# Compression stage of a two-layer decode kernel: page tiles turned by VectorE instead of TensorE, pages fetched by three queues

## The chip, the cores and the metric

The kernel runs on one core of a Trainium2 chip. The metric is the device time in microseconds of that core for one whole execution, from the first to the last instruction and what the runtime puts around them. Lower is better. The engines are TensorE (PE, with PEld for its weight loads), VectorE (DVE), ScalarE (ACT), GpSimd (POOL) and SyncE (SP); an engine name with a q (SPq, POOLq) is the sequencer that issues its DMAs.

## The reference, cut to what matters

The program is one step of a two-layer decoder for a prompt of 1024 tokens and eight sequences with a past of 8192 tokens each. The part that is changed is the compression of keys and values in the even layer. It runs for keys and values, on the prompt and on every page of the eight pasts:

```python
CMP_LEN, CMP_STRIDE, CMP_HID = 32, 16, 128
def gather_pages(pool, page_table):
    g = pool[page_table]
    return g.reshape((g.shape[0], g.shape[1] * g.shape[2]) + g.shape[3:])

def nsa_compress(rows, pe, w1, w2):
    B, L, G, D = rows.shape
    r = CMP_LEN // CMP_STRIDE
    n_chunk = L // CMP_STRIDE
    n_cmp = n_chunk - r + 1
    ch = rows[:, :n_chunk * CMP_STRIDE].reshape(B, n_chunk, CMP_STRIDE, G, D)
    blk = jnp.concatenate([ch[:, j:j + n_cmp] for j in range(r)], axis=2)
    blk = blk + pe[:, None, :].astype(blk.dtype)
    flat = jnp.swapaxes(blk, 2, 3).reshape(B, n_cmp, G, CMP_LEN * D)
    return jax.nn.silu(flat @ w1) @ w2
```

Every window of 32 tokens (two chunks of 16) of each of two key-value groups is a row of 2048 numbers, which a hidden layer of 128 and an output layer of 64 reduce to one row. All data is 32-bit float. A page holds 128 tokens; of each token's 512 numbers the compression reads the first 256 (keys and values, two groups, 64 each), which is 1 KB.

## The kernel before, in words

The program runs its stages one after the other with a barrier between them: projection of the even layer, compression, prompt attention, attention of the sequences, output, and the same for the odd layer. The function `compress` is one stage. In it the work is cut into 17 units: one for the prompt, then two for each of eight sequences. A unit of a sequence is 32 pages in four rounds of eight. Each unit has two layers, x = 2u for keys and x = 2u + 1 for values; there are 34 layers.

The pages of a round lie in one of six slots of the buffer `pairs` (`SLOTS`). SyncE fetches the even rounds, GpSimd the odd ones, eight DMAs of a page each, with the page numbers read from the page table into registers just ahead (`load`, L1445 and L1449). A slot is fetched again when its round has been turned.

TensorE turns each 128 x 128 piece of a round with the identity (`turn`, L1512), since the hidden layer needs the 64 numbers of a head on the partitions. The results lie in PSUM, and VectorE and ScalarE copy one half each to `xT` (`copy_turned`, L1429). VectorE then takes the differences of even and odd chunks into `xd` (L1578, L1584, L1585). TensorE multiplies `xT` and `xd` by the weights (24 products of a layer, L1544; each is two passes, so the trace has 48 rows). VectorE joins (L1599) and, after ScalarE's tanh (L1669), activates (L1608); TensorE does the output layer (`out_layer`, L1522); VectorE copies it to `res` (`leave`, L1617), and SyncE stores it (L1458, L1460).

Each engine's order is written out by hand. On TensorE the four turns of the next unit stand between the products of a layer, at the products 2, 8, 14 and 20. On VectorE a layer's iteration is: join, even difference, activate, copies, odd difference, copies, leave, copies.

Of the kernel before, what the change touches and what calls it, by code (L numbers as in the profile page):

```python
# [7 lines left out]
F32 = mybir.dt.float32  # L8
ALU = mybir.AluOpType
# [57 lines left out]
def constants():  # L67
# [486 lines left out]
class Gates:  # L554
# [9 lines left out]
    def __init__(self, nc, E, name, sb, sem, junk):  # L564
# [7 lines left out]
        self.table = sb("table", [128, self.NP], mybir.dt.int32)  # L572
        self.after, self.after2 = sb("after", [128, 128]), sb("after2", [128, 128])
# [43 lines left out]
    def tensor(self, pe, job):  # L617
# [7 lines left out]
        if w >= self.NP:  # L625
            if job == self.LOGS + 5:
# [5 lines left out]
                nc.tensor.matmul(E.PS[:, 256:384], E.ones[:], rows, start=True, stop=True)  # L632
# [124 lines left out]
class BiasRows:  # L757
# [14 lines left out]
    def gpsimd(self, pool):  # L772
# [9 lines left out]
        kind(1)  # L782
        at = 0
# [58 lines left out]
    def first(self, dve):  # L842
        self.nc.vector.memset(self.cmp_b[:, :, 63:120], NEG)
# [522 lines left out]
def early_loads(sp, E):  # L1366
    for k in range(2):
        for f in range(2):
            sp.dma_start(E.early_w[:, k, f], E.cmp_w1[0, k, 1024 * f:1024 * f + 1024].rearrange("(c p) h -> p c h", p=128)).then_inc(E.early_w_in, 16)
    sp.dma_start(E.early_pe[:], E.cmp_pe[0].rearrange("k (c l) d -> (k c) (l d)", l=2)).then_inc(E.early_pe_in, 16)  # L1370
    sp.dma_start(E.early_w2[:], E.cmp_w2[0].rearrange("k h d -> h k d")).then_inc(E.early_w2_in, 16)


def compress(nc, E, name):
# [4 lines left out]
    SLOTS = 6  # L1379

# [6 lines left out]
    n_dma = [4 if units[u][0] is None else 8 for u, q in source]  # L1387
    landed = lambda n: 16 * sum(n_dma[x] for x in range(n + 1) if x % SLOTS == n % SLOTS)
    turn_no = lambda u, kv, q: 2 * first_group[u] + kv * units[u][2] + q
    all_turns = lambda x: turn_no(x // 2, x % 2, units[x // 2][2])  # L1390
# [3 lines left out]
    pages_of = E.cache_nsa[0].rearrange("n p x g d -> n p (x g d)")  # L1394
    with ExitStack() as s:
# [16 lines left out]
        (ready, setup, turned, hidden, tanh_ok, x_ok, silu, out_mm, made, junk, zeroed, diff_ok, both_mm, both_ok, pb_ok) = map(sem, (  # L1412
            "ready", "setup", "turned", "hidden", "tanh_ok", "x_ok", "silu", "out_mm", "made", "junk", "zeroed",
            "diff_ok", "both_mm", "both_ok", "pb_ok"))
        copied = [sem(f"copied{l}") for l in range(2)]
        p_in = [sem(f"p_in{x}") for x in range(SLOTS)]
# [3 lines left out]
        def t_bank(k, l):  # L1420
            return 1024 * (k % 2) + 512 * l

        def copy_turned(eng, u, q, kv, l):
            k = turn_no(u, kv, q)
            eng.wait_ge(turned, k + 1)
            for g in range(2):
                dst = xT[64 * l:64 * l + 64, u % 2, kv, g, :, :, 32 * q:32 * q + 32].rearrange("p e l n -> p l e n")
                x = PS[64 * g:64 * g + 64, t_bank(k, l):t_bank(k, l) + 512].rearrange("p (n e l) -> p l e n", e=2, l=8)
                last = nc.vector.tensor_copy(dst, x) if l else nc.scalar.activation(dst, x, ACT.Copy)  # L1429
            last.then_inc(copied[l], 1)  # L1430

        def load(eng, n):

            u, q = source[n]
            b, h = units[u][0], units[u][1]
            x = n % SLOTS
            if n >= SLOTS:
                v, r = source[n - SLOTS]
                eng.wait_ge(turned, turn_no(v, 1, r) + 1)
            if b is None:  # L1440
                for i in range(4):
                    eng.dma_start(pairs[:, x, i], E.HE[256 * i:256 * i + 256, KCMP:KCMP + 256].rearrange("(p l) w -> p l w", l=2)).then_inc(p_in[x], 16)
            else:
                at = 32 * h + 8 * q
                _, pages = nc.values_load_multi_w_load_instructions(E.page_table[b:b + 1, at:at + 8], engines=(eng.engine,),  # L1445
                                                                    min_val=0, max_val=N_POOL - 1,
                                                                    skip_runtime_bounds_check_because="the page table names pages of the pool")
                for i in range(8):
                    eng.dma_start(pairs[64 * (i % 2):64 * (i % 2) + 64, x, i // 2],  # L1449
                                  pages_of[ds(pages[i], 1), :, 0:256].rearrange("x (p l) w -> (x p) l w", l=2)).then_inc(p_in[x], 16)  # L1450

        def store(eng, u):
            b, h, _, n = units[u]
            for kv in range(2):
                eng.wait_ge(made, 2 * u + kv + 1)
# [1715 lines left out]
```

## Time and profile before

| What | Value |
|---|---|
| Median of three runs | 3228.6 us (3217.34 to 3232.48) |
| Span of the profiled execution | 3220.8 us |
| Median of the runs less that span | 7.8 us |
| PE busy in the whole span | 2828.0 us (88%) |
| DVE, ACT, POOL busy in the whole span | 54%, 30%, 19% |
| Compression stage, from the barrier to its last store | 494.5 to 1008.4 us, 513.9 us |
| PE, DVE, ACT busy in it | 497.1, 392.8, 194.1 us |

The profiled execution's own time is not listed apart from its span, so the span is set beside the median of the runs. Shares over the whole span say little of a stage: each stage has another limit, and the stage that the change touches is read by itself, from the barrier ahead of it at 494.5 us to its last store at 1008.4 us.

### The profile page before, as it was taken

How to read it: one execution, taken by the hardware profiler on the slowest of the kernel's cores; microseconds unless marked ns; L12 is line 12 of the kernel's file. 1: busy time of each engine (PE TensorE's matmuls, PEld its weight loads, DVE VectorE, ACT ScalarE, POOL GpSimd, SP SyncE). 2: the span in 40 equal slices, each digit the busy share in tenths (PEclk: the TensorE clock that was granted, in tenths of full speed). 3: DMA queues.
4: the chain of work that ended last, by engine and by line, in shares of the span. 5: the costliest groups of instructions: out<-in, count | busy, mean ns of one | idle time of the engine just before them, and what ended most of it. 6: DMA issues, size and time to landing. Idle time of an engine off the chain costs nothing. (4 is left out here: it accounts for less than half of the span.)

```text
span 3220.8 us, 61576 instructions
## 1 busy us (share of the span) xinstructions
PE 2828.0 (88%) x21549; PEld 1884.6 (59%) x21549; DVE 1737.9 (54%) x4397; ACT 981.0 (30%) x2342; POOL 604.2 (19%) x965
## 2 busy tenths in 40 slices
PE   7899997999997899986778768899888869999877
PEld 3344457999996566654445534666456646666633
DVE  3433236887874666553445565543376645555523
ACT  1000003343433666651123311000155523444311
POOL 0000003233220000001166442000111113333100
PEclk9999998999998999986878978999899979999989
DMA  4455587665552322335599774443323039999552
GB/s 165 160 199 189 185 297 172 152 160 147 141 143 59 97 75 78 80 83 180 212 297 312 229 244 144 150 152 112 92 63 86 28 105 370 353 363 352 207 224 79
DMA packets 335775, 558.52 MB, mean 173 GB/s; under 512 B 71712, under 2 KB 220264, under 8 KB 331885
## 3 DMA queue, kind: packets, MB, share of 16 engines
q1 hardware_dynamic: 252572, 343.66, 34.6%
q0 software_dynamic: 55024, 176.16, 17.4%
q10 hardware_dynamic: 27876, 34.76, 3.1%
q8 instruction: 178, 2.92, 0.4%
q14 instruction: 125, 1.02, 0.1%
HBM read 492.66 MB, written 118.25 MB: 190 GB/s over the span
## 5 line engine op out<-in xcount | busy, mean ns | idle before, releaser
L1429 ACT ACTIVATE cmp_xT<-PS 64x512 f32<-64x512 f32 x260 | 153.9, 592 | 651.9 <-PE PS L1512 650.4
L1544 PE MATMUL PS<-cmp_xd,early 128*128 128x256 f32 (+1 forms) x1088 | 259.8, 379 | 0.0
L1429 DVE COPY cmp_xT<-PS 64x512 f32<-64x512 f32 x260 | 179.2, 689 | 56.7 <-PE PS L1512 51.9
L1544 PEld LDWEIGHTS PS<-cmp_xd,early 128*128 128x128 f32 x1088 | 196.4, 195 | 20.3
L1449 POOL DMA_DIRECT2D cmp_pairs<-in_cache_nsa x256 | 151.5, 599 | 298.4 <-issue 285.7
L2225 POOL DMA_DIRECT2D s_fox_kv<-in_cache_fox x256 | 137.7, 538 | 258.4 <-PE PS L2509 209.3
L1231 DVE CUSTOM_DVE_ANT_0 pa_S<-PS,pa_tb 128x128 f32<-128x128 f32 (+3 forms) x352 | 134.4, 420 | 83.6 <-PE PS L1105 39.8
L1327 ACT ACTIVATE pa_S<-pa_S,pa_st 128x63 f32<-128x63 f32 (+8 forms) x288 | 155.9, 545 | 30.4 <-DVE pa_st L1254 30.1
L2225 POOL DMA_DIRECT2D s_sel_kv<-in_cache_nsa x256 | 137.6, 537 | 84.9 <-issue 66.5
L1512 PE MATMUL PS<-ident,cmp_pairs 128*128 128x128 f32 x1040 | 140.0, 280 | 12.6 <-DMA cmp_pairs<-HE 6.5
L2474 PE MATMUL PS<-ident,s_fox_kv 128*128 128x128 f32 x1024 | 138.7, 279 | 8.4 <-DMA s_fox_kv<-in_cache_fox 5.4
L1512 PEld LDWEIGHTS PS<-ident,cmp_pairs 128*128 128x128 f32 x1040 | 125.9, 145 | 25.2 <-issue 13.1
L2424 DVE COPY s_fox_kT<-PS 128x512 f32<-128x512 f32 x128 | 88.4, 691 | 90.7 <-PE PS L2474 90.7
L2474 PEld LDWEIGHTS PS<-ident,s_fox_kv 128*128 128x128 f32 x1024 | 114.5, 142 | 35.9 <-issue 35.8
L2424 ACT ACTIVATE s_fox_kT<-PS 128x512 f32<-128x512 f32 x128 | 76.2, 596 | 191.3 <-PE PS L2474 191.3
L1544 PE MATMUL PS<-cmp_xT,cmp_w_sum 128*128 128x256 f32 (+1 forms) x544 | 126.7, 377 | 0.0
L1123 PE MATMUL PS<-ident,pa_S 128*128 128x128 f32 x668 | 105.2, 285 | 16.0 <-DVE pa_pT L1262 9.2
L3019 PE MATMUL PS<-out_o_w,out_o_mT 128*128 128x512 f32 x256 | 114.3, 605 | 1.7 <-ACT out_o_mT L2819 1.7
L1123 PE MATMUL PS<-ident,fox_S 128*128 128x128 f32 x576 | 89.5, 292 | 28.6 <-DVE fox_pT L1262 21.6
L2474 PE MATMUL PS<-ident,s_sel_kv 128*128 128x128 f32 x512 | 77.8, 294 | 38.9 <-DMA s_sel_kv<-in_cache_nsa 36.3
L503 PE MATMUL PS<-even_wa,even_xT 128*128 128x512 f32 (+1 forms) x256 | 110.1, 573 | 0.0
L503 PE MATMUL PS<-even_wt,even_front 128*128 128x512 f32 (+1 forms) x256 | 108.9, 568 | 0.0
(539 smaller groups left out, 5648.9 us busy)
## 6 DMA issues: line engine op xcount, KB each, us to landing
s_fox_kv<-in_cache_fox POOLq DMA_DIRECT2D x256, 256.0 KB, 6.9
s_fox_kv<-in_cache_fox SPq DMA_DIRECT2D x256, 256.0 KB, 7.9
cmp_pairs<-in_cache_nsa SPq DMA_DIRECT2D x256, 128.0 KB, 4.1
cmp_pairs<-in_cache_nsa POOLq DMA_DIRECT2D x256, 128.0 KB, 4.2
s_sel_kv<-in_cache_nsa POOLq DMA_DIRECT2D x256, 128.0 KB, 5.1
s_sel_kv<-in_cache_nsa SPq DMA_DIRECT2D x256, 128.0 KB, 5.2
out_dil_sample<-in_cache_dil_w SPq DMA_DIRECT2D x8, 4088.0 KB
HE<-even_o ACTq DMA_DIRECT2D x56, 256.0 KB, 2.1
```

What stands on the lines that cost most here:

```text
L503: last = nc.tensor.matmul(bank(k, 128)[:, 0:n], rows_[:, kk], w[:, kk, 0:n], start=(kk == 0), stop=(kk == KH - 1))
L1123: last = nc.tensor.transpose(t_at(g, kw, 128 * x, 128 * x + 128), S[:, i % 4, h, j * kw:j * kw + kw], E.ident[:])
L1231: V.tensor_tensor_reduce(out=to, in0=ps, in1=bias_, scale=1.0, scalar=-3.0e38, op0=ALU.add, op1=ALU.max, accum_out=m_)
L1327: nc.scalar.activation(x, x, ACT.Exp, bias=st[:, i % 4, h:h + 1], accum_out=ms[:, p % 2, n, h, 1:2] if turned_rows[p] else o[:, p % 2, n, ...
L1429: last = nc.vector.tensor_copy(dst, x) if l else nc.scalar.activation(dst, x, ACT.Copy)
L1449: eng.dma_start(pairs[64 * (i % 2):64 * (i % 2) + 64, x, i // 2], pages_of[ds(pages[i], 1), :, 0:256].rearrange("x (p l) w -> (x p) l w", ...
L1512: last = nc.tensor.transpose(PS[:, at:at + 128], pairs[:, n % SLOTS, i, l, kv * 128:kv * 128 + 128], E.ident[:])
L1544: last = nc.tensor.matmul(dst, weight, src, start=(l == 0), stop=(l == 7))
L2225: eng.dma_start(kv[:, n % US, i % PG, :], pages_of[ds(pages[i], 1), :, column:column + 2 * W].rearrange("x p w -> (x p) w")).then_inc(kv_i ...
L2424: last = nc.vector.tensor_copy(dst, ps) if e else nc.scalar.activation(dst, ps, ACT.Copy)
L2474: last = nc.tensor.transpose(t_bank(n)[:, at:at + 128], kv[:, n % US, i, p * 128:p * 128 + 128], E.ident[:])
L3019: last = nc.tensor.matmul(PS[0:n, at:at + 512], mT[:, i % 2, k, 0:n], w[:, k, 512 * c:512 * c + 512], start=(k == 0), stop=(k == KT - 1))
```

## The change

The tile of a round is laid out anew. Token 4t + q of a page goes to partition 32q + t, so that a page is 128 partitions of 256 numbers, and a transposition within 32 x 32 blocks already puts what the hidden layer sums over on the partitions (token modulo 4, and 32 of a head's 64 numbers). The weights are loaded in the order that fits. One VectorE instruction turns a whole round from `pairs` to `xT`; TensorE's transpositions, the PSUM tiles between and the copies of both engines go.

Pages 0 to 4 of each round are fetched by GpSimd, one gather each, whose 128 row numbers stand in a column of `early_rows`; that table is made once in the projection stage (two DMAs on GpSimd's queue and one VectorE instruction). Pages 5 and 6 are fetched by SyncE and page 7 by ScalarE, with four DMAs of 32 partitions each, because the partitions of a page are no longer in the order of its tokens. The page numbers are read into registers once in a unit. The copy of the result (`leave`) and its stores move to ScalarE.

Outside the stage: the constants `halves` and `group_of` are loaded no more, `ones` moves to the odd layer's gates and is filled by VectorE, `c_all` is allocated later, and the weights come in 16 DMAs instead of four.

```diff
+    BY_POOL, BY_SP, BY_ACT = (0, 1, 2, 3, 4), (5, 6), (7,)
-        pairs = sb("pairs", [128, SLOTS, 4, 2, 256])
-        xT = sb("xT", [128, 2, 2, 2, 2, 8, 128])
+        pairs = sb("pairs", [128, SLOTS, 8, 256])
+        xT = sb("xT", [128, 2, 8, 8, 128])
...
+        def load_by_register(eng, n, mine, pages):
+
+            u, r = source[n]
             x = n % SLOTS
             if n >= SLOTS:
+                eng.wait_ge(turned, n - SLOTS + 1)
+            for i, y in enumerate(mine):
+                for q in range(4):
+                    eng.dma_start(pairs[32 * q:32 * q + 32, x, y], tokens_of[ds(pages[len(mine) * r + i], 1), q, :, 0:256].rearrange("x t w -> (x t) w")).then_inc(p_in[x], 16)
...
             @block.gpsimd
             def _(pool):
-                for n in range(1, len(source), 2):
-                    load(pool, n)
+                for n in range(1, len(source)):
...
+                    if n >= SLOTS:
+                        pool.wait_ge(turned, n - SLOTS + 1)
+                    for y in BY_POOL:
+                        at = N_PAGES * b + 32 * h + 8 * r + y
+                        nc.gpsimd.indirect_dma_start(pairs[:, x, y], None, halves_of, bass.IndirectOffsetOnAxis(E.early_rows[:, at:at + 1], 0)).then_inc(gathered[x], 16)
...
+                def turn(u, q):
+
+                    if q < rounds_of(u):
+                        n = first_group[u] + q
+                        hold(gathered[n % SLOTS], landed(n_gather, n))
+                        dve.wait_ge(p_in[n % SLOTS], landed(n_direct, n))
+                        dst = xT[:, u % 2, :, :, 32 * q:32 * q + 32].rearrange("p b c (y i) -> p y b i c", i=4)
+                        V.transpose(dst, pairs[:, n % SLOTS]).then_inc(turned, 1)
...
                 for x in range(NX):
                     u, kv = x // 2, x % 2
                     if x:
                         join(x - 1)
+                    if kv:
+                        turn(u + 1, 2)
+                    if x:
+                        activate(x - 1)
+                    if kv:
+                        turn(u + 1, 3)
                     if x + 1 < NX:
                         even_differences(x + 1)
-                    if x:
-                        activate(x - 1)
-                    copies(u + 1, kv, 0)
-                    if x + 1 < NX:
                         odd_differences(x + 1)
-                    copies(u + 1, kv, 1)
-                    if x:
-                        leave(x - 1)
-                    copies(u + 1, kv, 2)
-                    copies(u + 1, kv, 3)
+                    if not kv:
+                        turn(u + 1, 0)
+                        turn(u + 1, 1)
```

On VectorE, in the middle of the stage, one layer before reads as follows; a unit is two such layers, and L1429 is the copy of turned pieces.

```order
L1599 TENSOR_TENSOR cmp_xb<-PS,cmp_both 128x512
L1578 TENSOR_TENSOR cmp_xd<-cmp_xT 128x2048
L1608 SCALAR_TENSOR_TENSOR cmp_hid<-cmp_th,cmp_xb 128x512
L1429 COPY cmp_xT<-PS 64x8x2x32 x2
L1585 TENSOR_TENSOR cmp_xd<-cmp_xT 128x16x127
L1429 COPY cmp_xT<-PS 64x8x2x32 x2
L1617 COPY cmp_res<-PS 128x256
L1429 COPY cmp_xT<-PS 64x8x2x32 x4
```

A whole unit of the changed kernel on VectorE, from the first join to the turns of the next unit's first two rounds:

```order
L1594 TENSOR_TENSOR cmp_xb<-PS,cmp_both 128x512
L1565 STREAM_TRANSPOSE cmp_xT<-cmp_pairs 128x8x8x4x8
L1603 SCALAR_TENSOR_TENSOR cmp_hid<-cmp_th,cmp_xb 128x512
L1565 STREAM_TRANSPOSE cmp_xT<-cmp_pairs 128x8x8x4x8
L1572 TENSOR_TENSOR cmp_xd<-cmp_xT 128x2048
L1580 TENSOR_TENSOR cmp_xd<-cmp_xT 128x16x127
L1594 TENSOR_TENSOR cmp_xb<-PS,cmp_both 128x512
L1603 SCALAR_TENSOR_TENSOR cmp_hid<-cmp_th,cmp_xb 128x512
L1572 TENSOR_TENSOR cmp_xd<-cmp_xT 128x2048
L1580 TENSOR_TENSOR cmp_xd<-cmp_xT 128x16x127
L1565 STREAM_TRANSPOSE cmp_xT<-cmp_pairs 128x8x8x4x8 x2
```

Sixteen copies and two copies of results in a unit have gone, four transpositions have come, and the even and the odd difference of a layer now stand back to back.

On GpSimd, in the same place, a round before begins with the page numbers, and then goes on with one register move and one DMA for each of its eight pages:

```order
L1445 TENSOR_LOAD in_page_table_ptr
L1445 REGISTER_ALU
L1445 TENSOR_LOAD in_page_table
L1449 ISA
L1449 DMA cmp_pairs<-in_cache_nsa 64x2x256
```

In the changed kernel GpSimd's whole stage is this, where each row with `early_rows` is a gather of one page and 315 stands for 63 rounds of five:

```order
L1491 DMA cmp_pairs<-in_cache_nsa,early_rows 128x256 x5
L1493 MEMSET cmp_zero 8x128
L1496 DMA kc_s<-cmp_zero 8x128
L1496 DMA vc_s<-cmp_zero 8x128
L1491 DMA cmp_pairs<-in_cache_nsa,early_rows 128x256 x315
```

GpSimd had half of the rounds and now has a part of every round, and its queue holds nothing between the gathers but the wait for a slot.

## Rows read from the trace of the kernel before

**Rows 1.** Windows, most of the stage: engine busy us (instructions), granted clock, DMA share, GB/s.

```profile
527.00:1008.00 481.00, 475.80 (x2847) 429.04 (x2846) 379.04 (x435) 186.97 (x333) 137.21 (x232) 1.00 0.57 136
```

**Rows 2.** Timeline of PE, one layer: start us, us, engine, line, what, count.

```profile
714.90 1.46 PE L1544 MATMUL PS<-cmp_xT,cmp_w_sum 128*128 128x256 f32 x6
...
729.65 1.46 PE L1544 MATMUL PS<-cmp_xT,cmp_w_sum 128*128 128x256 f32 x6
```

**Rows 3.** Timeline of PE at the stage's end, a layer without turns.

```profile
987.42 1.00 PE L1522 MATMUL PS<-early_w,cmp_hid 128*128 128x64 f32 x8
...
998.68 1.00 PE L1522 MATMUL PS<-early_w,cmp_hid 128*128 128x64 f32 x8
```

**Rows 4.** Groups by line in the stage: count, busy us, mean ns, idle before.

```profile
L1429 DVE COPY cmp_xT<-PS 64x512 f32<-64x512 f32 x260 | 179.2, 689 | 56.7 <-PE PS L1512 51.9
L1429 ACT ACTIVATE cmp_xT<-PS 64x512 f32<-64x512 f32 x260 | 153.9, 592 | 651.9 <-PE PS L1512 650.4
L1512 PE MATMUL PS<-ident,cmp_pairs 128*128 128x128 f32 x1040 | 140.0, 280 | 12.6 <-DMA cmp_pairs<-HE 6.5 <-DMA cmp_pairs<-in_cache_nsa 4.7 <-DVE cmp_xT L1429 1.5
```

**Rows 5.** Timeline of DVE, the parts of one layer that stay, and leave.

```profile
716.11 2.29 DVE L1578 TENSOR_TENSOR cmp_xd<-cmp_xT 128x2048 f32<-128x2048 f32 x1
718.48 0.69 DVE L1608 SCALAR_TENSOR_TENSOR cmp_hid<-cmp_th,cmp_xb 128x512 f32<-128x512 f32 x1
...
720.62 2.27 DVE L1585 TENSOR_TENSOR cmp_xd<-cmp_xT 128x2032 f32<-128x2032 f32 x1
...
725.58 0.42 DVE L1617 COPY cmp_res<-PS 128x256 f32<-128x256 f32 x1 [1.26 <-PE PS L1522]
```

**Rows 6.** Timeline of POOL in the odd layer: all four gathers of the program.

```profile
2011.84 1.43 POOL L596 DMA_INDIRECT odd_L<-in_cache_fox_logf,odd_table  x1 [2.96 <-DMA odd_table<-in_page_table]
2013.57 0.97 POOL L596 DMA_INDIRECT odd_L<-in_cache_fox_logf,odd_table  x1 [0.30 <-issue]
...
2100.38 1.02 POOL L596 DMA_INDIRECT odd_L<-in_cache_fox_logf,odd_table  x1 [0.30 <-issue]
...
2146.34 1.59 POOL L596 DMA_INDIRECT odd_L<-in_cache_fox_logf,odd_table  x1 [0.30 <-issue]
```

**Rows 7.** Timeline of DVE beside the first and the last of these gathers.

```profile
2011.07 1.28 DVE L342 SCALAR_TENSOR_TENSOR odd_front<-odd_front,odd_st 128x1024 f32<-128x1024 f32 x1
...
2145.35 1.69 DVE L371 TENSOR_TENSOR odd_wt<-odd_wt,odd_wa 128x1472 f32<-128x1472 f32 x1
...
2147.30 0.16 DVE L730 TENSOR_TENSOR odd_f<-odd_os,odd_bf 32x16 f32<-32x16 f32 x1
```

**Rows 8.** Page fetches: issue ns min/median/max; timeline rows; KB and us to landing.

```profile
L1449 SPq DMA_DIRECT2D cmp_pairs<-in_cache_nsa x256: 537/537/2992, 497.3 to 950.2; - x128
L1449 POOL DMA_DIRECT2D cmp_pairs<-in_cache_nsa x256: 598/598/652, 498.5 to 945.3; - x128
719.34 6.58 SPq L1449 DMA_DIRECT2D cmp_pairs<-in_cache_nsa  x8
498.52 3.62 POOL L1449 DMA_DIRECT2D cmp_pairs<-in_cache_nsa  x6 [2.50 <-issue]
cmp_pairs<-in_cache_nsa POOLq DMA_DIRECT2D x256, 128.0 KB, 4.2
L1442 ACTq DMA_DIRECT2D cmp_pairs<-HE x4: 621/632/639, 494.5 to 496.5; - x4
```

**Rows 9.** Timeline rows: the stage's begin, last copies, last store; one constant's load.

```profile
494.51 0.20 POOL L1488 MEMSET cmp_zero<- 8x128 f32 x1 [226.93 <-POOLq L148]
979.42 1.39 DVE L1429 COPY cmp_xT<-PS 64x512 f32<-64x512 f32 x2 [1.13 <-PE PS L1512]
1007.98 0.43 SPq L1460 DMA_DIRECT2D vc_s<-cmp_res  x1
3.37 0.47 SPq L3050 DMA_DIRECT2D halves<-const_halves  x1
```

**Rows 10.** Windows, a stretch of a later stage; columns as in rows 1.

```profile
1452.00:1510.00 58.00, 37.57 (x370) 24.08 (x371) 14.77 (x56) 2.61 (x5) 12.94 (x16) 0.50 0.50 150
```

More of the change, by code:

```diff
@@ L734, in first @@
         V.memset(self.f[:, TILES, :], 0.0)
+        V.memset(self.ones[:], 1.0)
         dve.wait_ge(self.l_in[0], 16)
@@ L1386, in compress @@
     source = [(u, q) for u in range(NU) for q in range(units[u][2])]
[L1387 to L1390, printed above, removed]
+    n_gather = [0 if units[u][0] is None else len(BY_POOL) for u, q in source]
+    n_direct = [4 if units[u][0] is None else 4 * len(BY_SP) + 4 * len(BY_ACT) for u, q in source]
+    landed = lambda v, n: 16 * sum(v[x] for x in range(n + 1) if x % SLOTS == n % SLOTS)
     ODD, EVEN = 0, 1
@@ L1416, in compress @@
-        p_in = [sem(f"p_in{x}") for x in range(SLOTS)]
+            "even_ok", "odd_ok", "both_mm", "both_ok", "pb_ok"))
+        gathered, p_in = ([sem(f"{n}{x}") for x in range(SLOTS)] for n in ("gathered", "p_in"))
         stored = [sem(f"stored{x}") for x in range(2)]
         zero_out = sem("zero_out")
[L1420 to L1430, printed above, removed]
@@ L1436, in load @@
+        def load_by_register(eng, n, mine, pages):
+            u, r = source[n]
             x = n % SLOTS
             if n >= SLOTS:
[L1438 to L1455, printed above, removed]
-                dst = ((E.kc_p, E.vc_p)[kv] if b is None else (E.kc_s, E.vc_s)[kv][b]).rearrange("(i two) w -> i two w", two=2)
-                at = 128 * h
-                eng.dma_start(dst[at:at + n, 0], res[0:n, u % 2, kv, EVEN]).then_inc(stored[u % 2], 16)
-                a = 0 if h else 1
-                eng.dma_start(dst[at - 1 + a:at - 1 + n, 1], res[a:n, u % 2, kv, ODD]).then_inc(stored[u % 2], 16)
+                eng.wait_ge(turned, n - SLOTS + 1)
@@ L1528, in hidden_layer @@
                     m = n if u else PE_AT + 1
-                    turns = {6 * q + 2: q for q in range(rounds_of(u + 1))}
-                    for l in range(2):
-                        hold(copied[l], all_turns(x))
-                    hold(made, x - 1)
+                    hold(turned, first_group[u + 1])
                     for c in range(24):
@@ L1631, in _ @@
                     for half, w in ((0, EVEN), (1, ODD)):
-                        at = 2048 + 16 * kv + 8 * half
-                        V.tensor_copy(xd[:, kv, w, :, :, PE_AT], PS[:, at:at + 8].unsqueeze(1).to_broadcast([128, 2, 8]))
-                copies(0, 0, 0)
-                copies(0, 1, 0)
+                        for f in range(2):
+                            at = 2048 + 16 * f + 8 * kv + 4 * half
+                            V.tensor_copy(xd[:, kv, w].rearrange("p (g f) c n -> p g f c n", g=2)[:, :, f, :, PE_AT], PS[:, at:at + 4].unsqueeze(1).to_broadcast([128, 2, 4]))
+                turn(0, 0)
                 even_differences(0)
@@ L1695, in _ @@
                         curve(x - 1)
-                    copies(u + 1, kv, 0)
                     if u:
                         take_both(x)
-                    for q in range(1, 4):
-                        copies(u + 1, kv, q)
+                    if x >= 2:
+                        leave(x - 2)
+                        store(x - 2)
+                    for y in range(2):
+                        load(first_group[u + 1] + 2 * kv + y + 4)
                     if not u:
@@ L1703, in _ @@
                 curve(NX - 1)
+                for x in range(NX - 2, NX):
+                    leave(x)
+                    store(x)
 def small_attentions(nc, E, name):
```

176 lines of the change are left out of this document (97 added, 79 removed).

## The prediction

> **What bounds the kernel now.** I read the stage alone, not the whole span: first the windows, then the timelines of TensorE, VectorE and GpSimd in it, then the only gathers that the program has. In the windows [rows 1] PE is busy 475.8 of 481 us at the full level of its clock (granted 1.00, 2.4 GHz), VectorE 379, ScalarE 187. So the stage is TensorE's from end to end; the other engines' waits in it are mostly waits for TensorE's turns (ScalarE's copies waited 650.4 us for them [rows 4], part of it ahead of the stage). In the timeline of PE [rows 2] the same place of two successive layers stands at 714.90 and 729.65: 14.75 us a layer, 29.5 us a unit, and 16 units make 472 of the stage's 513.9 us. At the end of the stage nothing is left to turn [rows 3], and the output layers stand at 987.42 and 998.68: 11.26 us. The difference, 3.49 us a layer, is what the turns cost TensorE.
>
> **The change part by part.**
>
> TensorE loses the 1040 transposes. Ceiling of the gain: 32 layers x 3.49 = 112 us, a unit of 22.5 us. Its products keep count and width. What comes next in line decides how much of this arrives.
>
> VectorE, per unit. Away go 16 copies of 0.689 us [rows 4] and two result copies of 0.42 [rows 5], 11.9 us. What stays is two even and two odd differences, 2 x (2.29 + 2.27) = 9.1, and two joins and two activations of 0.69, 2.8 [rows 5]. What comes is four transpositions of 2048 numbers a partition. The trace has none. The nearest row is the even difference, the same 2048 numbers from SBUF to SBUF, 2.29; I take that, 9.2 a unit. Above it, a second pass over the data would make 4.6, 18.3 a unit; below 2.29 it would gain nothing, since VectorE then isn't last. With 13 spaces of 0.08 (716.11 + 2.29 to 718.48 [rows 5]) and one tanh of 0.6 to 1 us that no other work covers, VectorE needs 21.1 + 1.8 = 22.8 us a unit, about TensorE's 22.5.
>
> ScalarE, per unit. Away go 16 copies of 0.592 [rows 4], 9.5 us. What comes is 16 page DMAs of 0.63 (the ACTq row [rows 8]), 10.1; two result copies, at most 0.59 each; four stores of 0.43 [rows 9], 1.7; one read of page numbers, 2.50 (the idle time ahead of GpSimd's round [rows 8]). With what it keeps, some 2.3, that is 18 us. Queued behind the page DMAs are the tanh and the bias row that VectorE's joins wait for; since ScalarE ends a layer's queue some 2 us before the next join, I cost that at nothing. If an issue took 0.9 us instead, that cover would be gone and each layer would lose 2 us.
>
> SyncE, per unit: 32 DMAs, half the size of the old ones in rows and four to a page. 0.537 is the median issue; a round of eight took 6.58 in the timeline, 0.82 each [rows 8]. With 2.5 for the page numbers that is 19.7 to 28.8 us; I take the lower, as the stores that stood in this queue have gone.
>
> GpSimd, per unit: 20 gathers. The program's four gathers are the only rows [rows 6]. One was clean, right behind another: 0.97 us, with 0.30 of "issue" ahead of it, though nothing kept it waiting. The third took 1.02 with the same 0.30. So the pitch is 1.27, and 20 x 1.27 = 25.4 us. Those moved 8 KB a row and these move 1 KB; the number of rows, 128, is the same, and I take the price to go by rows. Bounds: 0.97 if the 0.30 goes away in a long queue (19.4 us), and 1.55 to 1.68 with the stalls below (31 to 34). I take 1.27, the clean pair's own. GpSimd is then last: 25.4 against 22.8 and 22.5. The wait for a slot doesn't hold it, since it has six slots and is the slowest. What a page lands in was 4.2 us [rows 8], and the rounds ahead cover it.
>
> Here stands what speaks against this choice. The first gather took 1.43 us; VectorE was in an operation with two inputs in SBUF until 2011.07 + 1.28 = 2012.35, and the gather ended 0.92 later. The last took 1.59; such an operation ended at 2147.04, and the gather ended 0.89 later [rows 6, 7]. Both look as if a gather waits until such an operation ends. After that a small operation of the same kind (0.16 us, at 2147.30) ran inside the rest of the gather and was not held [rows 7], so only the gather's begin seems to need what VectorE holds. The direct DMAs of GpSimd, 598/598/652 ns in a stage full of such differences, were never held [rows 8].
> The Trainium skill, SBUF — State Buffer, section "SBUF: two separate sides", says that VectorE and GpSimd share a pair of SBUF ports as an exclusive lock, and that a VectorE operation with two SBUF inputs takes it against a GpSimd operation that reads SBUF. By that rule every gather that comes up inside a difference would wait; the two rows agree with it, and its result is the second rival below.
>
> Sum. GpSimd's part: 494.5 [rows 9] + 320 x 1.27 = 406.4, + 1.4 for the zero rows that it still writes = 902.3. Landing 4.2, transposition 2.3: 908.8. In the trace the last copies end at 980.8 and the last store at 1008.4 [rows 9], 27.6 us of products, joins and stores that stay. So the stage ends at 936.4, 72.0 us earlier. At the program's begin two constants' loads of about 0.5 go [rows 9]; the new table costs VectorE one operation of 512 columns, at most 0.7, beside a busy TensorE. I take -0.5 for both together. 3220.8 - 72.5 = 3148.3 of span; with the 7.8 us that the median stands above the span: 3156 us.
>
> **The rivals.**
>
> First, VectorE and TensorE are last. If a queue of 320 gathers runs at 0.97 and isn't held, GpSimd needs 19.4 and a unit 22.8 us: 16 x 2.6 = 42 us less, 3114 us. For it: the 0.30 may be hidden once the queue is long. Against it: the second gather already stood ready behind a first that took 1.43, and had its 0.30 all the same.
>
> Second, slower than before: the hold by VectorE's differences. They take 9.1 us of a unit. A gather comes up every 1.27 us, so the first meets a difference 0.64 after its begin on average and waits 1.64. It runs 0.9 + 0.3 when the even difference ends, the next meets the odd one 1.2 in and waits about 1.05. Two layers: 5.4, with 0.4 for the activations 5.8 us a unit, 93 us in 16 units: 3249 us. If none gets in between the even and the odd difference, which now stand back to back, a layer costs 3.9 and a unit 8.2: 131 us, 3287 us. The point from which it decides: 72.5 / 16 = 4.5 us of stall a unit, 1.1 us a difference; above it the change loses. For it: two rows of two. Against it: two rows are few, spans on GpSimd are rough, and a stalled gather may take its 0.30 along during the stall; with 0.97 as the base, 19.4 + 5.8 = 25.2 is the forecast again.
>
> Third, the transposition takes two passes: VectorE then needs 32.0 us a unit, 16 x 6.6 = 106 us above the forecast, 3262 us. Nothing in the trace shows it, and nothing excludes it.
>
> Fourth, TensorE's clock. In a stretch in which PE was busy 37.57 of 58 us the granted clock was 0.50, the lower level of 1.2 GHz [rows 10]. In the forecast PE is busy 22.5 of 25.4, and as soon as it were slow it would be busy all the time. If half of the units ran at the lower level (45 us a unit), the time would be 16/2 x 19.6 = 157 us above the forecast, 3313. I hold it for unlikely.
>
> **How the numbers follow.** Forecast, GpSimd paces at about 1.27 us a gather, stalls and all: 0.41, 3156, between 3135 and 3205 (SyncE at 0.82 an issue would give 16 x 3.4 = 54 more, 3210). First rival 0.20, 3114. Second 0.27, 3249 to 3287. Third 0.06, 3262. Fourth and others 0.06. The range leaves out the upper half of the second rival, most of the fourth and a little below the first: 3106 to 3262. Within 0.5% (16 us, about what a measurement of this kernel can tell from no change) is what a smaller stall or a slow SyncE leaves: 0.10, out of the forecast's upper end and the second rival's lower. Faster 0.62, slower 0.28.
>
> **What would show it.** Right: the stage ends near 936 us; gathers stand 1.27 us apart in a row, also while VectorE is in its differences; VectorE's transpositions take about 2.3 and wait for the gathers; PE's layers stand 12.7 us apart. First rival: gathers under 1.1 us apart, GpSimd waits for slots, layers 11.4 apart. Second: gathers of 2 us and more that end about 0.9 after a difference ends. Third: transpositions over 4 us. Fourth: a granted clock of 0.50 in the stage. The forecast is wrong in its base if the price of a gather goes by bytes and not by rows, or if the last of a round is SyncE's or ScalarE's page.

## The result and the profile after

| | Before | After |
|---|---|---|
| Median of the runs | 3229.9 us (20 runs) | 3239.2 us (20 runs, 3226.4 to 3248.1) |
| Ratio | | 1.0034, 95% interval 1.0022 to 1.0045 |
| Span of the profiled execution | 3220.8 us | 3235.4 us |
| One unit in the middle of the stage | 29.5 us | 30.4 us |

The forecast was 3156 us and faster. The change costs 9 us instead, 0.3%: inside the band of 16 us that the prediction called no change, and on its slow side, while the forecast was faster. One execution of the kernel before took 3503 us; the median leaves it without weight.

Windows of after, the stretch of [rows 1], same columns:

```profile
527.00:1008.00 481.00, 406.52 (x1795) 350.04 (x1795) 401.62 (x207) 43.24 (x113) 360.22 (x297) 0.89 0.47 138
```

PE has lost its turns (475.8 to 406.5 us busy) and ScalarE its copies, as planned. But no engine is full: the stage is no longer TensorE's, and it is no shorter either. At its end, where nothing waits, a layer is the 11.26 us of [rows 3] (timeline of PE):

```profile
992.93 1.00 PE L1513 MATMUL PS<-early_w,cmp_hid 128*128 128x64 f32 x8
...
1004.19 1.00 PE L1513 MATMUL PS<-early_w,cmp_hid 128*128 128x64 f32 x8
```

So TensorE by itself would allow the 112 us of the ceiling, and something else eats them. The page's groups for the two new operations (count, busy us, mean ns, idle before):

```profile
L1491 POOL DMA_INDIRECT cmp_pairs<-in_cache_nsa,early_rows x320 | 384.5, 1201 | 325.0 <-POOLq L147 227.7
...
L1565 DVE STREAM_TRANSPOSE cmp_xT<-cmp_pairs 128x2048 f32<-128x2048 f32 x65 | 236.8, 3677 | 56.8 <-DMA cmp_pairs<-in_cache_nsa,early_rows 51.5
```

A gather has a mean of 1.20 us, a transposition of 3.68, and VectorE stood 51.5 us waiting for gathers. The mean of the gathers hides two kinds. Timeline of POOL across the differences of two layers (start, us, what, idle before):

```profile
712.43 0.95 POOL L1491 DMA_INDIRECT cmp_pairs<-in_cache_nsa,early_rows  x1 [0.30 <-issue]
713.68 2.49 POOL L1491 DMA_INDIRECT cmp_pairs<-in_cache_nsa,early_rows  x1 [0.30 <-issue]
716.48 1.88 POOL L1491 DMA_INDIRECT cmp_pairs<-in_cache_nsa,early_rows  x1 [0.31 <-issue]
718.66 0.95 POOL L1491 DMA_INDIRECT cmp_pairs<-in_cache_nsa,early_rows  x1 [0.30 <-issue]
719.91 2.91 POOL L1491 DMA_INDIRECT cmp_pairs<-in_cache_nsa,early_rows  x1 [0.30 <-issue]
723.13 1.88 POOL L1491 DMA_INDIRECT cmp_pairs<-in_cache_nsa,early_rows  x1 [0.30 <-issue]
725.31 0.95 POOL L1491 DMA_INDIRECT cmp_pairs<-in_cache_nsa,early_rows  x1 [0.30 <-issue]
```

and of DVE, with the same even difference ten units apart at the ends:

```profile
652.02 2.29 DVE L1572 TENSOR_TENSOR cmp_xd<-cmp_xT 128x2048 f32<-128x2048 f32 x1
...
713.06 2.29 DVE L1572 TENSOR_TENSOR cmp_xd<-cmp_xT 128x2048 f32<-128x2048 f32 x1
715.27 2.27 DVE L1580 TENSOR_TENSOR cmp_xd<-cmp_xT 128x2032 f32<-128x2032 f32 x1
...
719.72 2.29 DVE L1572 TENSOR_TENSOR cmp_xd<-cmp_xT 128x2048 f32<-128x2048 f32 x1
721.92 2.27 DVE L1580 TENSOR_TENSOR cmp_xd<-cmp_xT 128x2032 f32<-128x2032 f32 x1
724.11 7.28 DVE L1565 STREAM_TRANSPOSE cmp_xT<-cmp_pairs 128x2048 f32<-128x2048 f32 x2
...
955.65 2.29 DVE L1572 TENSOR_TENSOR cmp_xd<-cmp_xT 128x2048 f32<-128x2048 f32 x1
```

Read the two side by side. The gather of 713.68 comes up inside the even difference (to 715.35) and ends at 716.17, 0.82 after it. The next comes up at 716.48 inside the odd one (to 717.54) and ends 0.82 after that. The same twice more at 719.91 and 723.13. From 500 us on 62 gathers of the stage took over 1.1 us, and 60 of them end 0.81 to 0.83 after the end of a difference. Beside transpositions (from 724.11) a gather takes its 0.95. The four held ones lose 1.54 + 0.93 + 1.96 + 0.93 = 5.4 us a unit; over the stage it is 384.5 - 320 x 0.947 = 81 us, 5.1 a unit. (955.65 - 652.02) / 10 = 30.36 us a unit is then 20 x (0.95 + 0.30) = 25.0 and the holds. The 0.30 stands ahead of a held gather as well.

The opposite doesn't happen: the even difference at 713.06 begins inside the gather of 712.43 and takes its 2.29 all the same. The Trainium skill, SBUF — State Buffer, section "SBUF: two separate sides", describes an exclusive lock that such a VectorE operation takes against a GpSimd operation that reads SBUF, and that blocks the loser whole; the trace agrees for the gathers (0.95 becomes 1.88 to 2.91), not for the differences, which no gather delays here.

Two theories were put to the test. **A**: GpSimd, with its holds, paces the stage, and VectorE comes next. **B**: VectorE with its transposition of 3.68 us paces it, and the held gathers only hang beside.

### The profile page after: what moved, and what is told of

The parts are those of the page before. It is cut to its first block and busy times, and to the rows that moved or that the text cites. A ratio compares the mean times of both kernels' runs of the same rounds, so it can differ in the third digit from the quotient of the medians.

```text
span 3235.4 us, 59729 instructions
## 1 busy us (share of the span) xinstructions
PE 2771.9 (86%) x20509; PEld 1815.5 (56%) x20509; DVE 1770.2 (55%) x4174; ACT 834.2 (26%) x2116; POOL 838.2 (26%) x1030
## 5 line engine op out<-in xcount | busy, mean ns | idle before, releaser
L1491 POOL DMA_INDIRECT cmp_pairs<-in_cache_nsa,early_rows x320 | 384.5, 1201 | 325.0 <-POOLq L147 227.7
L1534 PE MATMUL PS<-cmp_xd,early 128*128 128x256 f32 (+1 forms) x1088 | 273.5, 412 | 0.0
L1565 DVE STREAM_TRANSPOSE cmp_xT<-cmp_pairs 128x2048 f32<-128x2048 f32 x65 | 236.8, 3677 | 56.8 <-DMA cmp_pairs<-in_cache_nsa,early_rows 51.5
L1534 PEld LDWEIGHTS PS<-cmp_xd,early 128*128 128x128 f32 x1088 | 225.6, 217 | 32.1 <-issue 0.2
L1676 ACT ACTIVATE cmp_both<-PS,cmp_pb 128x256 f32<-128x256 f32 (+1 forms) x34 | 15.4, 454 | 460.5 <-DMA cmp_pairs<-in_cache_nsa 443.8
L1661 ACT ACTIVATE cmp_th<-cmp_xb 128x512 f32<-128x512 f32 (+1 forms) x34 | 20.8, 611 | 430.3 <-DVE cmp_xb L1594 430.3
L1534 PEld LDWEIGHTS PS<-cmp_xT,cmp_w_sum 128*128 128x128 f32 x544 | 105.4, 202 | 29.7 <-issue 16.1
L1129 PE MATMUL PS<-ident,fox_S 128*128 128x128 f32 x576 | 91.1, 296 | 28.5 <-DVE fox_pT L1268 21.7
L1513 PE MATMUL PS<-early_w,cmp_hid 128*128 128x64 f32 (+1 forms) x272 | 48.6, 340 | 76.1 <-DVE cmp_hid L1603 76.1
```

Of the source, the lines that this page charges most:

```text
L1129: last = nc.tensor.transpose(t_at(g, kw, 128 * x, 128 * x + 128), S[:, i % 4, h, j * kw:j * kw + kw], E.ident[:])
L1491: nc.gpsimd.indirect_dma_start(pairs[:, x, y], None, halves_of, bass.IndirectOffsetOnAxis(E.early_rows[:, at:at + 1], 0)).then_inc(gathere ...
L1513: last = nc.tensor.matmul(PS[0:n, at:at + 64], hid[:, kv, w, g, 0:n], w2[:, kv, :], start=True, stop=True)
L1534: last = nc.tensor.matmul(dst, weight, src, start=(l == 0), stop=(l == 7))
L1565: V.transpose(dst, pairs[:, n % SLOTS]).then_inc(turned, 1)
```

## The experiments

**1. No operation that holds.** The second input of both differences comes from zeros in PSUM, in a part of it that nothing else uses in this stage (the diff shows the even one, the odd one alike).

```diff
+                def from_psum(n):
+                    return PS[:, 0:2048].rearrange("p (b c n) -> p b c n", b=4, c=4)[:, :, :, 0:n]
-                    V.tensor_tensor(xd[:, kv, EVEN, :, :, 0:n], xT[:, u % 2, 4 * kv:4 * kv + 4, 0:4, 0:n], xT[:, u % 2, 4 * kv:4 * kv + 4, 4:8, 0:n], ALU.subtract).then_inc(even_ok, 1)
+                    V.tensor_tensor(xd[:, kv, EVEN, :, :, 0:n], xT[:, u % 2, 4 * kv:4 * kv + 4, 0:4, 0:n], from_psum(n), ALU.subtract).then_inc(even_ok, 1)
```

> The even and odd differences take their second input from PSUM (a bank of zeros) in place of the odd chunks in SBUF: none of the long operations of the stage reads two tensors of SBUF any more. The differences are then not those of the reference; counts and shapes stay. Theory A (GpSimd's gathers, held up by the two-input differences, pace the stage at 30.3 us a unit; VectorE with 28.5 us a unit stands close behind): all gathers near 0.95 us, GpSimd waits for slots, a unit takes VectorE's 28.5, and 16 x 1.8 = 29 us and a little more at the ends go: 3200 to 3212 us. Rival B (VectorE's transposition of 3.68 us is what the stage goes by, and the held gathers hang beside it): the holds go, but the time stays within 5 us of 3239.

Measured: 3189.0 us, ratio to before 0.988 (0.986 to 0.991). Groups of 527 to 940 us:

```profile
L1491 POOL DMA_INDIRECT cmp_pairs<-in_cache_nsa,early_rows x297 | 284.2, 957 | 97.7 <-issue 89.3 <-DVE cmp_xT L1565 8.4
...
L1565 DVE STREAM_TRANSPOSE cmp_xT<-cmp_pairs 128x2048 f32<-128x2048 f32 x61 | 222.7, 3686 | 0.2 <-DMA cmp_pairs<-in_cache_nsa,early_rows 0.2
...
L1575 DVE TENSOR_TENSOR cmp_xd<-cmp_xT,PS 128x2048 f32<-128x2048 f32 x31 | 70.8, 2284 | 2.7 <-DVE cmp_xT L1565 0.5
```

The differences last as long as before (2.28), the gathers fall to 0.957 (the longest from 2.92 to 1.40), VectorE's wait for them from 51.5 us to nearly nothing, and the time by 50 us. Theory B falls. A unit is now 27.1 us, VectorE's own; A had put that at 28.5, too high, so the gain came out larger than the expected 3200 to 3212.

**2. A transposition that writes in a row.** From the second unit on:

```diff
+                        if u:
+                            dve.drain()
+                            dst = xT[:, u % 2, 2 * q:2 * q + 2].rearrange("p b c n -> p (b c n)").rearrange("p (y f) -> p y f", y=8)
```

> From the second unit on a transposition writes its 2048 numbers in a row into the slot in place of 512 pieces of 4 numbers, with a drain ahead of it; the numbers land in other columns, so the result is not the reference's. It asks why the transposition takes 3.68 us. If the pieces are why, it falls to about 2.3 and VectorE needs 23 us a unit; if the operation itself is, it stays within 0.1 us of 3.68. Theory A: the time stays within 6 us of 3239 either way, since GpSimd paces. Rival B: if the transposition falls to 2.3, a unit falls by some 5 us and the time by 70 us or more.

Measured: 3241.8 us, ratio 1.004 (1.002 to 1.005). From the page:

```profile
L1491 POOL DMA_INDIRECT cmp_pairs<-in_cache_nsa,early_rows x320 | 385.8, 1206 | 325.1 <-POOLq L147 227.9
...
L1568 DVE STREAM_TRANSPOSE cmp_xT<-cmp_pairs 128x2048 f32<-128x2048 f32 x65 | 151.6, 2332 | 140.2 <-DMA cmp_pairs<-in_cache_nsa,early_rows 132.8
```

VectorE saves 85 us of work and waits 81 us longer for gathers. That is what a faster engine off the path looks like, and it shows the price of the operation itself: 2.33, near the forecast's 2.29. The other 1.35 us of 3.68 come from where it writes.

**3. Both edits** (the diffs of 1 and 2 together).

> Both edits together: second inputs of the differences from PSUM, and the transposition into one row. Result not the reference's. Theory A with a transposition of 2.3 us: nothing holds the gathers and VectorE needs 23 us a unit, so GpSimd paces at its own 20 x 1.25 = 25.0: 16 x 5.3 = 85 us less, 3150 to 3160 us, what the prediction forecast. If the transposition stays at 3.68: as the run without holds alone, about 3205. Rival B: as the flat transposition alone.

Measured: 3164.1 us, ratio 0.980 (0.977 to 0.982), 4 above the expected range; a unit is 25.3 us. Against experiment 2 only the holds differ: 77.8 us, 4.9 a unit. The first instruction of the next stage (weight loads of PE: ns, first and last start us), before, after and in this run:

```profile
L1101 PEld LDWEIGHTS PS<-pa_kd,pa_qT x64: 186/192/393, 1019.5 to 1069.1; 128*128 128x128 f32 x64
```

```profile
L1107 PEld LDWEIGHTS PS<-pa_kd,pa_qT x64: 186/193/395, 1025.7 to 1077.6; 128*128 128x128 f32 x64
```

```profile
L1107 PEld LDWEIGHTS PS<-pa_kd,pa_qT x64: 189/228/393, 947.4 to 999.1; 128*128 128x128 f32 x64
```

The forecast's sum had the stage end 72.0 us earlier than before. With its two conditions made true, no held gather and a transposition of 2.3, the next stage begins 72.1 earlier (1019.5 to 947.4). The whole time is 65.5 us below before and not 72, so that some 6 us are not the stage's.

**4. Fewer gathers, more on SyncE** (four, three and one pages of a round):

```diff
-    BY_POOL, BY_SP, BY_ACT = (0, 1, 2, 3, 4), (5, 6), (7,)
+    BY_POOL, BY_SP, BY_ACT = (0, 1, 2, 3), (4, 5, 6), (7,)
```

> Pages by GpSimd 4 of 8, SyncE 3, ScalarE 1 (5, 2, 1 before); result unchanged. Theory A: GpSimd needs 16 x 1.25 + about 4.5 of holds = 24.5 us a unit and stands behind VectorE's 28.5; the time falls by about 30 us to 3205 to 3215. Rival B: VectorE's work is the same, the time stays within 5 us of 3239. If SyncE's twelve direct DMAs a round should be too many (above 2.3 us each in a unit of 28 us, against 0.32 measured), it would be slower.

(The bound in the last sentence is a slip: 28 us over 48 DMAs is 0.58 each, not 2.3.) Measured: 3263.6 us, ratio 1.011 (1.008 to 1.013), against both theories. Timeline of SP and the waits of 527 to 1000 us:

```profile
649.90 299.95 SPq L1455 DMA_DIRECT2D cmp_pairs<-in_cache_nsa  x443
```

```profile
DVE cmp_xT L1565 <- DMA cmp_pairs<-in_cache_nsa: 69.0, 31, 5.1
```

SyncE never paused: 443 issues in 299.95 us are 0.68 each with the reading of page numbers, about 0.65 without. The instruction has a median of 0.316 us in the trace, but the register work around it takes as long again, and 48 of them with the page numbers fill the 31.9 us of a unit. VectorE now waits for SyncE's pages. This miss was in the expectation: 0.32 was read where 0.65 is the pitch.

**5. The split 4, 2, 2.**

```diff
-    BY_POOL, BY_SP, BY_ACT = (0, 1, 2, 3, 4), (5, 6), (7,)
+    BY_POOL, BY_SP, BY_ACT = (0, 1, 2, 3), (4, 5), (6, 7)
```

> Pages by GpSimd 4 of 8, SyncE 2, ScalarE 2; result unchanged. The run with three pages on SyncE showed that SyncE needs 48 x 0.65 = 31.2 us a unit and became the bound; this one leaves SyncE at two. Theory A: GpSimd 16 x 1.25 + 4.7 = 24.7 us a unit, SyncE 32 x 0.65 + 2 = 23, VectorE 27.1 as in the run without holds; that is the bound, and the time is that of that run, 3185 to 3200 us. Rival: ScalarE's sixteen page DMAs a layer (8 took 4.0 to 4.6 us, so 8 to 9.2) stand ahead of the tanh, a layer takes longer than 15 us and the time is 3240 or more.

Measured: 3209.0 us, ratio 0.995 (0.994 to 0.997). A unit is 27.3 us, as theory A has it, with the holds still there (the longest gather takes 2.91) but no longer last: GpSimd now waits for slots, 35.5 us from 527 to 930. The time is 9 us above the expected range: another 15 us are lost once, at the begin, since ScalarE issues twice the DMAs for four rounds before it adds the bias row, and a join waits for that (waits of 494 to 600 us):

```profile
DVE cmp_xb L1594 <- ACT cmp_both L1676: 15.6, 2, 15.1
```

**6. The split 4.5, 2.5, 1**: five pages by gathers in even rounds and four in odd ones, two and three by SyncE.

```diff
+    by_pool = lambda r: BY_POOL[0:5 - r % 2]
+    by_sp = lambda r: BY_SP[1 - r % 2:3]
-                    for y in BY_POOL:
+                    for y in by_pool(r):
```

> Pages by GpSimd 5 and 4 of 8 in turn, SyncE 2 and 3, ScalarE 1 always; result unchanged. Theory A: GpSimd 18 x 1.25 + 4.9 = 27.4 us a unit, SyncE 40 x 0.65 + 1.5 = 27.5, VectorE 27.1: the three stand nearly level, a unit takes 27.5 to 28.5 and the time is 3190 to 3210. If gathers and SyncE's pages get in each other's way at the slot, as two queues that both have no slack, it is 3210 to 3230.

Measured: 3207.1 us, ratio 0.993 (0.990 to 0.995), a unit of 27.7 us. Experiments 5 and 6 leave every difference as it is and are faster than both kernels: with 16 gathers a unit the same holds no longer end last, and with 18 GpSimd, SyncE and VectorE stand about level, as expected.

**7. No holds, in a row, and 4, 2, 2** (the diffs of 1, 2 and 5 together).

> No held gathers (second input of the differences from PSUM), transposition in a row, split 4, 2, 2; result not the reference's. GpSimd then needs 20 us a unit and SyncE 23, TensorE 22.5, VectorE 22.5 to 23. If gathers still paced at their own price it would be 16 x 2.3 to 5 us below the 3164 of the run with five: 3110 to 3130. If the 25.3 us a unit of that run were not GpSimd's but the loop of tanh, join and difference, the time stays at 3155 to 3165.

Measured: 3196.6 us, ratio 0.991 (0.988 to 0.994), slower than with five gathers. Waits of 527 to 920 us:

```profile
ACT cmp_th L1668 <- issue: 261.9, 22, 15.0
...
DVE cmp_hid L1609 <- ACT cmp_th L1668: 72.4, 28, 5.5
```

ScalarE's tanh stands behind sixteen page DMAs of its own queue, and VectorE waits for it. Neither figure of the expectation had this; the cover that the prediction named for the tanh is gone at 32 DMAs a unit.

**8. Readers that step instead of the writer.** The layout in a row with the right readers, with the split 5, 2, 1 and with 4, 2, 2. The step at which TensorE reads is then 32 bytes in the turned pages and 16 in the differences, and the odd difference becomes two operations.

```diff
-        xT = sb("xT", [128, 2, 8, 8, 128])
+        xT = sb("xT", [128, 2, 32, 8, 4, 8])
-            return xT[:, u % 2].rearrange("p (k g f) c n -> p k g f c n", k=2, g=2)[:, kv, :, l % 2, 4 * e + l // 2]
+            return xT[:, u % 2].rearrange("p y (k g f) i c -> p k f c g y i", k=2, g=2)[:, kv, l % 2, 4 * e + l // 2]
```

> Result unchanged: the turned pages lie in the slot as the transposition writes them in a row, and the readers (products and differences) step over it instead; the odd differences become two operations. Transposition 2.3 us in place of 3.68, VectorE's differences perhaps 0.3 to 0.6 us longer a layer. Theory A: GpSimd still paces, with the same holds or slightly longer ones: 3235 to 3260 us. Rival B (VectorE's length paces): 16 x 4 = 65 us less, near 3175.

> Both that keep the result: the flat layout and the split 4, 2, 2. GpSimd 16 x 1.25 + about 5 of holds = 25 us a unit, VectorE about 23, SyncE 23, TensorE 22.5: 16 x 5.3 = 85 us below 3239: 3150 to 3170. If ScalarE's sixteen page DMAs a layer are too many, 3200 or more.

Measured: 3451.8 (1.070, 1.068 to 1.072) and 3465.5 us (1.074, 1.072 to 1.077). From the page of the first:

```profile
L1535 PE MATMUL PS<-cmp_xd,early 128*128 128x256 f32 (+1 forms) x1088 | 470.3, 599 | 0.0
...
L1535 PE MATMUL PS<-cmp_xT,cmp_w_sum 128*128 128x256 f32 (+1 forms) x544 | 234.3, 598 | 8.7 <-DVE cmp_xT L1566 8.7
```

VectorE got its 2.3, and TensorE's products went from 0.39 (turned pages) and 0.41 (differences) to 0.60 us, at 16 bytes as at 32: PE is busy 472.98 of the 473 us from 527 to 1000. Neither expectation had that.

**9. What a step costs.** (A step is the distance from one number to the next in a row of a partition.) Transpositions and products with different steps, side by side in one kernel; for instance

```diff
+                        elif (u + q) % 3 == 1:
+                            V.transpose(part.rearrange("p (y b c i) -> p y b i c", b=8, c=8, i=4), pairs[:, n % SLOTS]).then_inc(turned, 1)
```

> A measurement of two prices, not of a time: from the second unit on the transpositions write in turn in a row, in steps of 16 bytes and in steps of 128 bytes (512 bytes in the changed kernel), and six of the eight first products of a layer read the turned pages in runs of 32 numbers, in runs of 4, or single numbers 32 bytes apart. The result is not the reference's. If any step costs VectorE its 3.68 us, all but the row's 2.31 read about 3.68; if the width of the step does, 16 or 128 bytes lie between. For TensorE: single numbers 32 bytes apart took 0.611 us a product against 0.378 in a row; runs of 4 and of 32 numbers are expected near 0.38 if short runs are enough, near 0.6 if only a whole row is.

Instructions by line (ns min/median/max): runs of 32, runs of 4, single numbers 32 bytes apart for PE; in a row, 16 and 128 bytes apart for DVE.

```profile
L1538 PE MATMUL PS<-cmp_xT,cmp_w_sum x64: 379/379/634, 653.6 to 882.5; 128*128 128x256 f32 x64
```

```profile
L1540 PE MATMUL PS<-cmp_xT,cmp_w_sum x64: 379/379/634, 654.5 to 883.3; 128*128 128x256 f32 x64
```

```profile
L1542 PE MATMUL PS<-cmp_xT,cmp_w_sum x64: 592/610/610, 655.3 to 884.8; 128*128 128x256 f32 x64
```

```profile
L1579 DVE STREAM_TRANSPOSE cmp_xT<-cmp_pairs x21: 2311/2312/2315, 519.9 to 978.3; 128x2048 f32<-128x2048 f32 x21
```

```profile
L1581 DVE STREAM_TRANSPOSE cmp_xT<-cmp_pairs x22: 3802/3820/3876, 508.9 to 984.2; 128x2048 f32<-128x2048 f32 x22
```

```profile
L1583 DVE STREAM_TRANSPOSE cmp_xT<-cmp_pairs x21: 3631/3683/3757, 513.7 to 974.0; 128x2048 f32<-128x2048 f32 x21
```

The writer pays at 16 bytes already (3.82), and no more at 128 (3.68). The reader pays nothing while four numbers of 4 bytes stand together (0.379); standing alone they cost it 0.61 at 32 bytes, and 0.60 at 16 in experiment 8. The Trainium skill, SBUF — State Buffer, section "Door 1: The DMA port swizzle (why `[64,N]` ≈ `[32,N]`)", has lines of 16 bytes and full rate from two accesses to a line on; all six rows agree.

**10. No gathers, one DMA a page.** Six pages by SyncE, two by ScalarE, each by one DMA whose source runs over four quarters of 32 tokens.

```diff
-                for q in range(4):
-                    eng.dma_start(pairs[32 * q:32 * q + 32, x, y], tokens_of[ds(pages[len(mine) * r + i], 1), q, :, 0:256].rearrange("x t w -> (x t) w")).then_inc(p_in[x], 16)
+                eng.dma_start(pairs[:, x, y], tokens_of[ds(pages[len(mine) * r + i], 1), :, :, 0:256].rearrange("x q t w -> (x q) t w")).then_inc(p_in[x], 16)
```

> No gathers at all: a page is fetched by one direct DMA into all 128 partitions (four tokens apart by quarters) in place of four, six pages of eight by SyncE, two by ScalarE; result unchanged. Issues of SyncE a unit: 24 in place of 32. Theory A: nothing is left that VectorE's differences could hold, so VectorE's 27.1 us a unit paces, as in the run without holds: 3185 to 3195 us. If it was the four issues a page that cost, SyncE needs 24 x 0.65 = 16 us; if an issue costs by its rows, four times 0.65 for each, 62 us a unit and some 3700 us.

Measured: 3554.3 us, ratio 1.100 (1.098 to 1.103), neither the 3185 to 3195 nor the 3700 of the expectation. Windows, and SyncE's issues of 640 to 800:

```profile
527.00:900.00 373.00, 189.31 (x784) 160.95 (x784) 189.13 (x98) 21.13 (x54) 0.00 (x0) 0.74 0.27 90
```

```profile
L1454 SPq DMA_DIRECT2D cmp_pairs<-in_cache_nsa x75: 537/1287/4232, 639.6 to 797.5; - x75
```

The DMA engines are busy 0.27 at a steady 90 GB/s, and VectorE waits for pages. An issue takes 1.29 us in the median, against 0.54 in experiment 11 with the same 128 rows, so the rows of an issue are not what costs here. The Trainium skill, DMA: Bandwidth & Descriptors, section "Why a DMA increments its semaphore by 16 and not by 1", says that the outermost dimensions of a DMA's two sides set how many of the 16 engines it uses, the largest number up to 16 that divides both; four of 16 is 0.25, and the 0.27 of the trace agrees.

**11. One DMA a page with 16 outermost.** Token 16j + m goes to partition 8m + j, the weights follow, and the transposition writes in a row while its readers step by 8 bytes (turned pages) or read runs of 16 bytes (differences).

```diff
+    windows_of = E.cache_nsa[0].rearrange("n (j m) x g d -> n m j (x g d)", m=16)
+                eng.dma_start(pairs[:, x, y], windows_of[ds(pages[len(mine) * r + i], 1), :, :, 0:256].rearrange("x m j w -> (x m) j w")).then_inc(p_in[x], 16)
-        xT = sb("xT", [128, 2, 8, 8, 128])
+        xT = sb("xT", [128, 2, 32, 8, 4, 4, 2])
+                        dst = xT[:, u % 2, 8 * q:8 * q + 8].rearrange("p y b c i e -> p (y b c i e)").rearrange("p (y f) -> p y f", y=8)
```

> As the run before, and the tokens are dealt to the partitions in another order, so that the transposition writes in a row (2.31 us) and TensorE's readers step by 8 bytes (the turned pages) or read runs of 16 bytes (the differences, 0.379 us); result unchanged. VectorE then needs 27.1 - 4 x 1.37 + about 1 for odd differences in two operations = 22.6 us a unit. If products with a step of 8 bytes cost 0.38: TensorE's 22.5 and VectorE's 22.6 pace, 23 to 24 us a unit, 3115 to 3145 us. If they cost 0.61 like those with a step of 32 bytes: 16 x 0.23 = 3.7 us a unit more on TensorE, 26.2, near 3175.

Measured: 3153.1 us, ratio 0.977 (0.975 to 0.978), 86 us faster than the changed kernel. Windows, groups of 527 to 900 us, and SyncE's issues of 640 to 800:

```profile
527.00:900.00 373.00, 350.46 (x1684) 303.65 (x1685) 331.95 (x229) 41.04 (x107) 0.00 (x0) 0.97 0.59 178
```

```profile
L1567 DVE STREAM_TRANSPOSE cmp_xT<-cmp_pairs 128x2048 f32<-128x2048 f32 x62 | 141.7, 2303 | 24.8 <-DMA cmp_pairs<-in_cache_nsa 24.4
L1536 PE MATMUL PS<-cmp_xT,cmp_w_sum 128*128 128x256 f32 x480 | 111.1, 382 | 0.0
...
L1586 DVE TENSOR_TENSOR cmp_xd<-cmp_xT 128x1536 f32<-128x1536 f32 x30 | 60.6, 2021 | 0.0
L1589 DVE TENSOR_TENSOR cmp_xd<-cmp_xT 128x496 f32<-128x496 f32 x30 | 32.6, 1088 | 0.0
```

```profile
L1456 SPq DMA_DIRECT2D cmp_pairs<-in_cache_nsa x156: 539/540/1513, 640.1 to 797.1; - x156
```

DMAs of the same pages, the same size and on the same two queues now move 178 GB/s, the products keep their 0.38 at a step of 8 bytes, and a unit is 24.7 us. It is a little more than the expected 23 to 24, and the time a little above its range: the odd difference in two operations costs 3.1 us against 2.27 in one, 1.7 a unit where about 1 was expected, and SyncE, which issued 156 pages in 157 us, needs 24 us a unit and stands at the pace. That this is the same time as the forecast is chance: no gather is left in it.

## Why the prediction was wrong

- **TensorE's ceiling and its clock**: right. Layers of 11.26 us without turns at the stage's end; over the stage no run reached that. The clock in the stage fell from 1.00 to a mean of 0.89, not to the 0.50 of the fourth rival.
- **A gather's own price**, 1.27 us from one clean pair: right, 0.95 + 0.30 = 1.25 in the median, and the 0.30 of the first rival did not go away. It went by rows: 1 KB a row cost what 8 KB a row had cost in [rows 6].
- **The step that failed: GpSimd's term, 320 x 1.27, "stalls and all".** The prediction took for every gather "the clean pair's own" price, and so put the holds at nothing. It had read rightly that two of the four gathers in [rows 6] were held, and its second rival had the price, 5.4 us a unit for differences and 0.4 for activations, decisive from 4.5 on; as two rows are few, it got a chance of 0.27. In the stage 16 of the 20 gathers of a unit run clean and four meet a difference. These four cost 5.1 us a unit over the stage, and 4.9 between experiments 2 and 3. The way out that the text left itself, a stalled gather taking its 0.30 along, did not come. The last gather and the last store of the stage (timelines of POOL and ACT):

```profile
976.66 0.95 POOL L1491 DMA_INDIRECT cmp_pairs<-in_cache_nsa,early_rows  x1 [0.30 <-issue]
```

```profile
1014.35 0.45 ACTq L1697 DMA_DIRECT2D vc_s<-cmp_res  x1
```

The gathers end at 977.6 in place of the 902.3 of the sum, and the stage at 1014.8 in place of 936.4. So 75 of the 78 us by which the stage's end was missed are GpSimd's: 81 of holds, less 6 for the pitch of 1.25. The second rival's 3249 us was the nearest figure, and the measured 3239 lies in the stated range, 3106 to 3262, because that range took in half of this rival. Its other size, 8.2 a unit with no gather between the two differences, did not come: in the timeline of POOL one gets its begin in between.

- **The transposition**, 2.29 from the even difference: mis-sized, 3.68. The bounds (to 4.6) held, but as "a second pass" they named the wrong cause; it is the step of the writes. With it VectorE needs 27.1 us a unit, not 22.8. Alone it would have left about 38 us of gain (16 x (29.5 - 27.1); experiment 1 gained 41), and behind the held gathers it cost nothing (experiment 2).
- **SyncE's issues**, 0.537 to 0.82: 0.65, within the bounds, off the path with two pages a round and on it with three. **ScalarE**: covered with one page a round, as the prediction said, and not with two.
- **The 7.8 us from the span to the median**: each run of the changed kernel lies only 1.6 to 1.7 us above its own span. So most of the 7.8 was the distance of one profiled execution from the median, and by estimate some 5 of the 14.6 us between the two spans are of that kind.
- **The rest of the program**, put at -0.5 us: the next stage begins 6.2 us later than before (1025.7 against 1019.5), and the median is 9.3 longer. Experiment 3 leaves 6.6 us open as well (72.1 less 65.5), and so comes to 3164 and not to the forecast's 3156. In the two profiled executions the prompt attention, the next stage, takes 5 us longer, with the same TensorE instructions at a lower mean clock (windows, before and after, columns as in [rows 1]); why the clock is lower there stays open.

```profile
1019.50:1445.30 425.80, 372.34 (x3119) 255.68 (x3119) 263.07 (x1121) 259.44 (x773) 19.09 (x24) 0.96 0.33 83
```

```profile
1025.70:1456.80 431.10, 379.50 (x3119) 261.37 (x3119) 262.63 (x1117) 260.55 (x773) 18.34 (x23) 0.94 0.31 82
```

Shown is that the holds cost 78 us with a fast transposition and 50 with the slow one, which then binds. What exactly a gather needs from VectorE's operation at its begin is argued from times alone.

## What to carry to other kernels

When a trace has four rows of an operation that the change makes 320 of, sort them by what ran beside them, and price each kind by how often the new place has that company: here 16 clean ones and four held ones a unit. Before work is moved to a queue, measure its pitch there (start to start, 0.65), not the length of its instruction (0.32). And when an engine writes with a step so that another can read in a row, look for an order of the data in which their large operations go in a row, in runs of 16 bytes, or read in steps of 8: these were free here, and single numbers 16 bytes apart cost both engines 1.6 times as much. The order of tokens on the partitions was free to choose.

## What was not expected

- A transposition that writes 2048 numbers in steps of 16, 128 or 512 bytes takes 3.6 to 3.9 us against 2.31 in a row; a product of 256 columns read 16 or 32 bytes apart 0.60 to 0.61 against 0.38.
- A gather that meets a two-input difference waits for its end and takes 0.82 more; a difference that begins inside a gather takes its 2.29 all the same.
- Pages fetched by one DMA each moved at 90 GB/s with four outermost and at 178 with 16. The second kernel also lays its tokens out in another order, and its 178 is what the stage took at its pace, not a limit.
